# Relative bias and causal mask of near blocks: a product with exp(bias) on VectorE in place of bias matmuls

## The edit

The bias matmuls are gone, and the scores of near blocks start their banks themselves. The table is built once: the bias less its far value goes through Exp on ScalarE (ebx, into ebr), two matmuls with `anti` reverse it into banks 0 and 1 (flip), and VectorE copies it to EB in bf16 (eb). In each near step VectorE multiplies the 128 or 256 columns of both maps in pT by EB, in place (mul), and the value matmuls of such a step wait for that product, not for the exponential. The lists of all engines, the banks of the projections and the slots of two kinds of buffer are laid out anew; the loads of later weights wait for all units that read the buffer.

```diff
...
     "pe": (
-        "iiiiiiiiiiiiiiiiiiiiivvvvqkgiiiiiiiiiiiiiiiiiiiiivvvvqkgbabaqkvvvvbaRqkvvvvbababababababababababababasCsspgssppqsspCpsspkpsspkpsspCpsspkpssp"
...
+        "iiiiiiiiiiiiiiiiiiiiivvvvqkgiiiiiiiiiiiiiiiiiiiiivvvvqkgbabakvvvqkabvRvvqvbvbbabfbaabaabbaaababbabbaaasCsspgssppsqpssCppsskspkppssCpppsskspp"
...
-UNIT_BANKS = "45674567456745674567456745674567456745674567333333333333333333333333333333333333333333334536734567"
-TH_SLOTS = "0123012301230123012300123123010231230012132301230123130231023120"
-GATE_SLOTS = "0123203120312031"
+UNIT_BANKS = "64674565436745476535475763753763534753645357333333333333333333333333333333333333333333334576734567"
+TH_SLOTS = "0001131301231231232303203001321122121322001313123130101231033120"
+GATE_SLOTS = "0123203201301320"
...
+def near(i):
+
+    h, t, j = STEPS[i]
+    return (128, 256) if j == 4 * t - 1 else (0, 128) if j == 4 * t + 3 else (0, 256) if j >= 4 * t else None
...
+           "c": each("t_gc", each("gc", gates["act"])), "y": each("t_y", each("y", tc)), "l": [("lam",)], "x": [("ebx",)], "e": each("exp", range(len(STEPS))),
...
+    dve = {"0": [("setup",)], "1": [("eyes2",)], "2": [("lhsg",)], "3": [("gfar",)], "4": [("grow",)], "5": [("eb",)], "e": each("mul", [i for i in range(len(STEPS)) if near(i) is not None]), "6": [("lamq",)],
...
-    BT8 = A.alloc("BT8", [128, 4, 256], BF16)
-    anti = A.alloc("anti", [128, 128], BF16)
+    EB = A.alloc("EB", [128, 4, 256], BF16)
...
+    ebr = A.alloc("ebr", [128, 4, 256], BF16)
+    anti = A.alloc("anti", [128, 128], BF16)
...
         def scores(steps):
 
-            for i in steps:
-                if near(i) is not None:
-                    h = STEPS[i][0]
-                    lo, hi = near(i)
-                    wait_emptied(("scores", i))
-                    q.wait_ge("bt8", 1)
-                    for bank in plan.bank["scores", i]:
-                        e.matmul(ps[bank][:, 0:hi - lo], anti[:, :], BT8[:, h, lo:hi], start=True, stop=False, skip_group_check=True)
             for i in steps:
                 h, t, j = STEPS[i]
                 hs = h % 2
@@ -600,14 +595,17 @@
                 for c, bank in enumerate(plan.bank["scores", i]):
                     pr = slice(c * 64, (c + 1) * 64)
                     ins = e.matmul(ps[bank][:, 0:512 - c0], kT[hs][pr, j * 128:(j + 1) * 128], qT[hs][pr, t * 512 + c0:(t + 1) * 512],
-                                   start=near(i) is None, stop=True, skip_group_check=True)
+                                   start=True, stop=True)
                 ins.then_inc(signals["scores"], 1)
 
         def pv(i):
             h, t, j = STEPS[i]
             r = max(0, j - 4 * t)
             q.wait_ge("setup", 1)
-            q.wait_ge("exp", no["exp", i])
+            if near(i) is None:
+                q.wait_ge("exp", no["exp", i])
+            else:
+                q.wait_ge("mul", no["mul", i])
...
+        def flip():
+            wait_emptied(("flip",))
+            q.wait_ge("eyes2", 1)
+            q.wait_ge("ebx", 1)
+            for n in range(2):
+                ins = e.matmul(ps[n][:, :], anti[:, :], ebr[:, 2 * n:2 * n + 2, :].rearrange("p h c -> p (h c)"), start=True, stop=True)
+            ins.then_inc(signals["flip"], 1)
...
+            elif kind == "ebx":
+                q.wait_ge("bt_in", 16)
+                e.activation(out=ebr[:, :, :], in_=btf[:, :, :], func=AF.Exp).then_inc(signals["ebx"], 1)
...
-            elif kind == "bt8":
-                q.wait_ge("bt_in", 16)
-                q.wait_ge("eyes2", 1)
-                for h in range(4):
-                    ins = e.tensor_scalar(out=BT8[:, h, :], in0=btf[:, h, :], scalar1=8.0, scalar2=None, op0=ALU.mult)
-                ins.then_inc(signals["bt8"], 1)
+            elif kind == "eb":
+                q.wait_ge("flip", 1)
+                for n in range(2):
+                    ins = e.tensor_copy(EB[:, 2 * n:2 * n + 2, :].rearrange("p h c -> p (h c)"), ps[n][:, :])
+                ins.then_inc(signals["eb"], 1)
+            elif kind == "mul":
+                i, = a
+                lo, hi = near(i)
+                part = pT[i % 4][:, :, 0:hi - lo]
+                q.wait_ge("exp", no["exp", i])
+                q.wait_ge("eb", 1)
+                e.tensor_tensor(out=part, in0=part, in1=EB[:, STEPS[i][0], lo:hi].unsqueeze(1).to_broadcast([128, 2, hi - lo]),
+                                op=ALU.mult).then_inc(signals["mul"], 1)
...
-                    q.wait_ge("bt8", 1)
+                    q.wait_ge("eb", 1)
...
             elif what == "wab":
                 if n > 1:
-                    q.wait_ge("unit", no["unit", "a", n - 2, 3])
+                    q.wait_ge("unit", max(no["unit", w, n - 2, t] for w in ("a", "b") for t in range(4)))
                 e.dma_start(out=wab[n % 2][:, :, :], in_=wab_d[n]).then_inc(signals["wab_%d" % (n % 2)], 16)
             elif what == "wh":
                 if n > 1:
-                    q.wait_ge("unit", no["unit", "ga", n - 2, plan.last_ga[n - 2]])
+                    q.wait_ge("unit", max(no["unit", w, n - 2, t] for w in ("q", "k", "ga") for t in range(4)))
                 e.dma_start(out=wh[n % 2][:, :, :], in_=wh_d[n - 1]).then_inc(signals["wh_%d" % (n % 2)], 16)
...
```

More of the change, by code:

```diff
@@ L82 @@
     "pe": (
-        "iiiiiiiiiiiiiiiiiiiiivvvvqkgiiiiiiiiiiiiiiiiiiiiivvvvqkgbabaqkvvvvbaRqkvvvvbababababababababababababasCsspgssppqsspCpsspkpsspkpsspCpsspkpssp"
-        "spCpsspgsspppsspppssptspskpsspMpsspqpssppqsptspspsVpsspqpssppCsptsppsgsppsspqsspCpsspkpssptpspgssppsCpsskpsspkpsspCpspgpsspptspskpssMpsspqps"
-        "sppgpspsptspsVpsspqpsspqppssCpsstppgsspppqsspCsspkpsstppgssppsCpsskpsspkpsspCpspgpsspptspskpssMpsspqpssppgpspsptspsVpsspqpsspqppssCpsstppgsp"
-        "spcsspppssCpsscpsspstppsgpsspCsppcpsspcspsppCsspgpsspptspscpssppMspcspspgsspptspcVpccpcccctcctcmmmmmmmmmmoommoommmmmmoommoommmmmmmoommmoommm"
@@ L87 @@
-        "mmoommmmmoo"),
+        "iiiiiiiiiiiiiiiiiiiiivvvvqkgiiiiiiiiiiiiiiiiiiiiivvvvqkgbabakvvvqkabvRvvqvbvbbabfbaabaabbaaababbabbaaasCsspgssppsqpssCppsskspkppssCpppsskspp"
+        "ssCsppgsspspppssppspspspstpsskppMppssqsppsqsstpsppsVsspsspppqspCpptsspgspspspsqpssCsspkpspptspsgssppppCsspskpskppssCppssgppspptsspksspMpssqp"
+        "ppsgssppsptspsVsspsppqpsqsppCssptppssgpppssqppsCsskssptpssgpppspCsspsksppkspsCpsppgsspptpsskpsspMssppqspspgssppstspspVppssqppsqspsCspstppgps"
+        "sppscspppssCssppcspssptppssgspsCppcsspcsppppsCsspgsspptsspcsppppMsscpssppsgpssptcVccppcpcccctcctmmmmmmmmmomomoommmmmmomommoommmmmmomommommom"
@@ L88 @@
+        "mmmoommmmmoo"),
     "act": (
[L89 to L92, removed]
+        "vkvgkbvgvbvkbvkvbxbbbvbbbbbbbbbleeegeeSeeeekeekeeSeekeeeSeoooeSeeooogeeeeeeeekMeeeoooeeeeeeeLeReoooeyeegeyeeSeeeyekeeyeeSgeeoooeeekSekoooeee"
@@ L93 @@
+        "egeeekeeMeSeoooegeeeeeeLeoooReeeyeeyeegeeyeeeykeeSeSgeeoooeekeekoooeeegeeeeSkeeMeeSeoooegeeeeeeLoooeeReeyeeygeeyeceeeyeeSceeeoeooegeSecoooeS"
+        "eceeeSegeeeeceoMooeeceeegeeLRcoyooyccycccycccGGcGGGGGGGGGGGGGGGGQGGGGQNGQGQGGGNGGGNGGNGGGGGQNQGGNGGQGGNGQGGGGGNGGGGGQGGQGGNNGGQGGNQGGGGGGGGN"
+        "QGQGNGNGGGGGGGQZZQ"),
     "dve": (
-        "01vvqgvvqguu2q6v8vu34q7vvu5uuuuuuuuuuuuygqyyyrlodgsmrlofFdTsmfFMCCCqCqrloTdVsmfqFyrloTdAUsmgfFqAUAyUAUTgyrlodsmfyFrlodgTsmfFMCCCqCrlogdTsVmf"
@@ L95 @@
-        "FqrloqdysTAUmfgFAUAqUAUyTgyrlodsmfyFrlodgTsmfFMCCCqCrlogdTsVmfFqrloqdyTAUsmgfAUAUFcyAUcTgrloydsmcfFrlocdysmfgFTcMrloCCcdCCgsTmfFVcAUrloAccdU"
-        "AcTsmcUfFcTAUccccwWwWwWwWwWwWwWwWwWwWRijRhijhGDwWGDwWRijRhijhGDwWGDwWwWwWwWwWRijRhijhGDwWGDwWRijRhijhGDwWGDwWwWwWwWwWwWRijRhijhwWwWwWRijRhij"
-        "hwWwWwWwWwWRijRhijhHwWwWHwWwWwWRnzzijRnzijzEE"),
+        "0v1vqgvvuugvv2qq8v364uvquuuuuuu5uuu7uuuygqyeyeeeeeyeeroledsmrglfoFdTsmeeefCFeCeqCCrlqoMTedeVesemefqFrlyToAdsUmgqfyFAeAUTeUeeegAUeyerloeedsmf"
@@ L98 @@
+        "rlyodFgTesmefeeFMCeqCCrlgodeTeseVemCefqFroqldysmTAUgfAqAUUFyeeATeUeegeeyerelodsmfrlyoFgdTeesmeMeCCeqCfCrloFgdeeTeesmVfeqFrlqoydTAsUAmgfAcUey"
+        "eUeFAecUeTereelgeoydsmcfrFolcdysmfegTeFeeecCrColcdCMeeCgseTmVfFeecrAAolUUccdAccsmcTfFUATUcccwWcwwWWWwwwWWWwWwwWRwiRjWihWGwDRRijWwijhWwhGDWww"
+        "GDWjhGWwwRWWwRiDiwjhjGwWhGWDDRiRjWihwwjGWwDhWwWwWGwWRDwiRWijhWwwWjhwWRiwjRhiWwWwwWWjwhWRijRhijwWhHwWwHWwWwWRnizzjRnzizjEE"),
     "pool": (
-        "xxxxxxxxxxxxxxxxxxxx1xxxxYYYYoxQpoQpoQpSSSoYSQpYYoQpYoQpxoQpoSQSSYpSYYoQpYoQpoQpoSSSQSYpcYcoYQpcocQxYxpcocQpSSScoxcQcSpcccxxxxxxxxxxxmxxxxcc"
@@ L100 @@
-        "mccmmmmmmmmrrmmrrmmmmmmrrmmrrmmmmmmmrrGmDmmGDrrGmDmmGmDmrrmDmDmmmrZrZ"),
+        "xxx1xxxxxxxxxxxxxxxxxxxxxYYoQYpoYQpoQxpSSSoQpYSYoQpoQYYpoQpxSoQSYpSSoQpoYYYQpoQpoSSQSSYpcYocQpocQpxcYYoQxcpcxxSSScocQccpSxxxccxxcxmcmxmmxxmm"
+        "xmxxccxmxmrrmmrmmrmmmmmrmrmrmmrmmmmrmrmGmmrGDGmmDmrDGrmmDrmmmDmmDrZZr"),
     "sp": (
@@ L139, in pieces @@
           "s": each("scores", range(len(STEPS))), "p": each("pv", range(len(STEPS))), "t": each("tr", TILES), "m": each("mg", merge_units()),
-          "o": each("out", range(NTB))}
```

(23 more changed lines are left out.)

## The computation

```python
def diff_attention(q, k, v, lam, rel_bias):          # one block of 128 queries
    s = jnp.einsum('bqhcd,bkhcd->bhcqk', q_i, k).astype(jnp.float32) * scale  # (B,H,2,Q,S)
    bias = rel_bias.astype(jnp.float32)[t5_causal_bucket(q_pos, k_pos)]      # (Q,S,H)
    mask = k_pos[None, :] <= q_pos[:, None]                                  # (Q,S)
    s = jnp.where(mask, s + bias, -1e30)
    p = jax.nn.softmax(s, axis=-1)
    p = p[:, :, 0] - lam * p[:, :, 1]                                        # (B,H,Q,S)
    return jnp.einsum('bhqk,bkhe->bqhe', p.astype(v.dtype), v)

q, k, v, g_attn, glu, g_conv, gates = jnp.split(h @ w_in, SPLITS, axis=-1)
o = rms_norm(diff_attention(q, k, v, lam, rel_bias), subln_w) * (1.0 - lambda_init)
y_attn = (o * silu(g_attn)) @ w_attn_proj
u = layer_norm(causal_depthwise_conv(a * sigmoid(bgate), conv_w, conv_b))
y_conv = (silu(u) * silu(g_conv)) @ w_conv_proj + b_conv_proj
merged = sigmoid(gate_attn) * y_attn + sigmoid(gate_conv) * y_conv
return layer_norm(DEEPNORM_ALPHA * h + merged @ w_out)
```

## Where the time went without the edit

| what | us |
|---|---|
| time, median of 3 runs | 651.73 (651.46 to 651.82) |
| span of the profiled execution, slowest core | 648.1 |
| spans of all cores | 644.7 to 648.1 |
| TensorE matmuls busy | 593.0 (92%) |
| VectorE busy | 298.9 (46%) |
| ScalarE busy | 305.3 (47%) |
| GpSimd busy | 214.7 (33%) |

### Its profile

How to read it: one execution, slowest core, us unless ns; L and a number is a source line. 1 busy time by engine, 2 the same in 40 slices (tenths; PEclk the granted TensorE clock), 3 DMA queues, 4 the chain that set the end, 5 groups by cost and what they waited for, 6 DMA issues and landing times.

```text
span 648.1 us, 12391 instructions; the slowest of 8 cores (644.7 to 648.1 us)
## 1 busy us (share of the span) xinstructions
PE 593.0 (92%) x4223; PEld 310.2 (48%) x4282; DVE 298.9 (46%) x524; ACT 305.3 (47%) x462; POOL 214.7 (33%) x214
## 2 busy tenths in 40 slices
PE   3896999999999999899988986899999999999993
PEld 1342444454555555455544542344444444467771
DVE  1123321213666356635563676722266336634366
ACT  0221111367788778777886655322244233324442
POOL 8000000003162325222443437762222222227852
PEclk9998999999999999999999998899999999999997
DMA  8994272012301112121011434299123023112322
GB/s 110 169 154 73 62 135 36 12 51 53 77 16 40 49 37 55 43 52 43 1 40 31 73 61 97 43 165 212 36 97 131 32 66 122 74 29 82 145 90 83
DMA packets 28322, 48.27 MB, mean 74 GB/s; under 512 B 6079, under 2 KB 19812, under 8 KB 27876
## 3 DMA queue, kind: packets, MB, share of 16 engines
q0 software_dynamic: 9152, 19.93, 19.9%
q1 hardware_dynamic: 19108, 27.54, 13.8%
HBM read 50.13 MB, written 8.39 MB: 90 GB/s over the span
## 4 chain that ended last, share of the span: by engine, by line
PE 70%; DMA 8%; DVE 6%; issue 5%; POOL 4%; ACT 3%; SPq 2%; DVEq 0%; ACTq 0%; POOLq 0%
PE pd L509 43%; PE pd L673 8%; PE pd L622 8%; PE pd L564 5%; PE pd L602 5%; DMA xT<-xt 4%; DMA bcp<-b_conv_proj 2%; PE pd L592 2%; SPq L1233 1%; DMA wg<-w_gate 1%; DMA u<-upad 1%; POOL xT L1089 1%; DVE od L988 1%; ACT pT L742 1%; DVE th L825 1%
## 5 line engine op out<-in xcount | busy, mean ns | idle before, releaser
L742 ACT ACTIVATE pT<-pd 128x1024 bf16<-128x1024 f32 (+3 forms) x160 | 138.0, 901 | 37.7 <-PE pd L602 33.5
L509 PE MATMUL pd<-xT,wg 128*128 128x512 bf16 (+1 forms) x629 | 116.6, 336 | 1.5 <-DMA wg<-w_gate 0.9
L622 PE MATMUL pd<-vaug,pT 128*128 128x130 bf16 x1088 | 85.6, 221 | 2.6 <-ACT osb L751 1.7
L509 PEld LDWEIGHTS pd<-xT,wg 128*128 128x128 bf16 x640 | 62.5, 98 | 50.2 <-issue 1.4
L622 PEld LDWEIGHTS pd<-vaug,pT 128*128 128x128 bf16 x1088 | 65.2, 98 | 40.8 <-issue 31.3
L509 PE MATMUL pd<-xT,wh 128*128 128x512 bf16 x311 | 73.9, 379 | 8.3 <-DVE sga L825 3.2
L791 ACT ACTIVATE sg<-pd 128x512 f32<-128x512 f32 (+1 forms) x80 | 39.0, 508 | 87.2 <-PE pd L509 76.5
L1181 POOL TENSOR_TENSOR mergedT<-sg,sg 128x512 bf16<-128x512 f32 (+1 forms) x40 | 45.8, 1148 | 87.1 <-DVE sg L1013 87.1
L715 ACT ACTIVATE th<-pd 128x512 f32<-128x512 f32 x48 | 28.4, 599 | 75.9 <-PE pd L509 56.0
L509 PE MATMUL pd<-xT,wab 128*128 128x512 bf16 x251 | 58.1, 392 | 5.1 <-DVE vaug L891 4.7
L673 PE MATMUL pd<-wout,mergedT 128*128 128x512 bf16 x249 | 55.7, 379 | 0.5 <-POOL mergedT L1181 0.2
(11 more groups left out here) (121 smaller groups left out, 739.0 us busy)
## 6 DMA issues: line engine op xcount, KB each, us to landing
xres<-x SPq DMA_DIRECT2D x16, 512.0 KB, 3.5
y<-hres SPq DMA_DIRECT2D x14, 512.0 KB, 2.6
u<-upad SPq DMA_DIRECT2D x192, 33.8 KB, 1.9
wg<-w_gate POOLq DMA_DIRECT2D x8, 512.0 KB, 14.3
wh<-w_head POOLq DMA_DIRECT2D x3, 768.0 KB, 9.0
u<-upad SPq DMA_DIRECT2D x64, 33.7 KB, 1.9
xT<-xt POOLq DMA_DIRECT2D x8, 256.0 KB, 16.1
wab<-w_ab POOLq DMA_DIRECT2D x4, 512.0 KB, 16.7
```

The costliest lines, as they stand in the source:

```text
L509: ins = e.matmul(out, left(c), right(c), start=(c == 0), stop=(c == n - 1))
L622: ins = e.matmul(ps[own][:, col:col + 130], pT[i % 4][:, c, (rr - r) * 128:(rr - r + 1) * 128], vaug[:, j, h, :], start=(j == 0 and first) ...
L742: e.activation(out=pT[i % 4][:, :, 0:ncol], in_=src[:, :, 0:ncol], func=AF.Exp, scale=SCALE).then_inc(signals["exp"], 1)
```

## Expected

The prediction took TensorE to set the pace in the causal sweep; 651.7 us less 24.5 for the bias matmuls plus 5 for waits of the products gave 632 us, with 623 to 644 in eight of ten cases.

## On the chip

The edit saved 1.4% of the run time.

The kernel takes 642.73 us after (641.12 to 643.55) beside 651.78 before; the ratio of the times is 0.9862 (95% interval 0.9847 to 0.9877). It is faster by 9.0 us, where 19.7 us had been forecast. All times in this document are medians of runs in the chip's usual, fast state; one run each of two experiments (690.69 and 683.82 us) fell into a slower state and is left out.

What follows compares the result with a forecast made beforehand.

Steps and rivals of the forecast that it cites:

- TensorE sets the pace in the sweep: Causal sweep, 110 to 400 us: TensorE is busy 55.65 and 56.51 of 60 us in the full stretches.
- VectorE has room for the products: Sweep: VectorE, about 58% busy, has room on average for 76 added products of at most some 43 us.
- the main term: Sweep: the 152 bias matmuls hold TensorE's queue for 16.8 + 7.7 = 24.5 us, all on the path.
- the late stage: Late stage, where TensorE already runs 25.29 of 30 us at a clock of 0.83: claimed untouched by the change.
- The cross-check: Sweep timeline: 0.32 us per wide bias pair, 48 pairs make 15.4 us, close to their group's 16.8.
- The give-back of 5 us: Sweep: 5 us lost again to waits, as each product stands between an exponential and its value matmuls.
- the feared 0.4 us: Way to a slower kernel: 76 near steps each wait some 0.4 us longer for VectorE, 30 us, about 657 us.
- The forecast's 73% for VectorE: Sweep: with the products, VectorE's busy share rises from about 58% to some 73% of a shorter sweep.
- not 87: Sweep: ScalarE's busy share goes from 80% towards 87%.

## Review

### Why the prediction was wrong: the matmuls cost half of their busy time

The forecast was 632 us: the time before, less 24.5 us for the bias matmuls, plus 5 us for waits of the new products. Measured were 642.7 us. Right: the kernel became faster; TensorE sets the pace in the sweep; and VectorE has room for the products. Wrong: the size of the main term, and that the late stage would stay as it was. The sum also lacked the new order of items altogether; that its gains (3.4 us in the sweep, 2.9 at the start) and its loss (5.7 us in the merge) nearly cancel is luck.

- **The main cause: the removed matmuls held TensorE for some 12 to 15 us, not 24.5.** The forecast took the busy time of their two groups, 16.8 + 7.7 us. That time counts each matmul from its start to its end, 272 ns for 256 columns and 219 for 128, and so includes time in which a neighbour already runs. Read from the value matmuls to the score matmuls behind them, a wide pair moves these by 0.22 us and a narrow one by 0.11: 48 x 0.22 + 28 x 0.11 = 13.6 us, an estimate from three places. All of TensorE's busy time in the sweep fell by 11.6 us when the bias matmuls were left out of the kernel before, and by 14.6 when they were left out of the kernel in the new order (without products in both cases); it rose by 13.1 when each was issued twice in the kernel before, which made that kernel 11 us slower (651.57 to 662.62), not 24.5.
- **The cross-check used the wrong interval.** To confirm the 24.5 us the forecast took 0.32 us from the start of a bias pair to the score matmul behind it. But without the pair the score matmul starts 0.56 us after the first of eight value matmuls, while a bias matmul can start 0.46 us after it. That 0.1 us belongs to the score matmul with or without the pair, and only 0.22 of the 0.32 could be saved.
- **Two formulas of the Trainium skill agree with these numbers.** The Trainium skill, page "TensorE: Matmul & The Clock Gate", section "Single matmul latency", has (398 + N) / 2.4 ns for one matmul of N columns: 272 and 219 ns, as the trace shows. Its section "Back-to-back issue gap" has N / 2.4 + 2.5 ns from one isolated matmul to the next: 109 and 56 ns, so 0.22 and 0.11 us a pair, as the trace shows. For streams of weight loads and matmuls the same section gives some 81 ns at 128 columns; the narrow pairs, which do stand in a stream, measure 0.11 us for two, so here the isolated figure holds. The Trainium skill, page "Perfetto Trace Analysis", section "Identifying the Most-Contended Engine", calls matmul busy time no good measure of how close TensorE is to its roofline, because matmuls are pipelined. For the price of one group it was no good measure here either: 24.5 us for some 13.6.
- **Not all of that became time.** Without the bias matmuls the stretch from the first score matmul to the first merge matmul fell by 8.0 us in the old order (291.4 to 283.4) and by 10.9 in the new one (288.0 to 277.1). On one core of each kernel, TensorE's idle time in that stretch rose by 3.6 us in the old order (20.6 to 24.2) and by 3.6 in the new one (17.2 to 20.7). That idle time was not traced to one wait; its cause stays open.
- **The give-back of 5 us for waits of the products was twice what they cost.** Putting the products in, into the new order without bias matmuls, made the stretch 2.5 us longer (277.1 to 279.6). The products took 446 and 343 ns each, 30.5 us of VectorE in all, and only one value step waited for one of them for long (1.7 us), so the feared 0.4 us at each of the 76 near steps did not come. The 3.6 us of idle time above stand without any product, so they are not this term; that both together come near 5 us is luck. The forecast's 73% for VectorE is the share of a sweep of the old length; in a sweep 19.5 us shorter its own figures give some 78%. Measured were 68 and 71% in two stretches of 60 us, and ScalarE was busy there 80 and 79%, not 87.
- **The new order of items is a term that the sum did not have.** With the bias matmuls kept, the new order made the sweep 3.4 us shorter (291.4 to 288.0) and the merge 5.0 us longer (222.2 to 227.2); the kernel was 0.2% faster (0.9979, 0.9969 to 0.9988). It also shortened the start: up to the first score matmul the three kernels in the old order took 121.9 to 123.7 us and the four in the new one 119.0 to 120.2. In the old order TensorE waits there 2.9 to 6.0 us for a copy of the values by VectorE, on every core; in the new order this wait is gone, and one of 0.4 to 4.0 us for the weights of the convolution branch has come.
- **The late stage was called untouched, and lost 5.7 us.** This is the loss of the new order in the merge. In GpSimd's list the eight loads of the output weights now stood strewn among additions of the merge. The last was issued 1.7 us ahead of the first output matmul; TensorE waited up to 5.0 us, and behind these waits sixteen matmuls took 6.19 us in place of 3.62 at a granted clock of 0.57, close to the lower of the clock's two levels (1.2 of 2.4 GHz). With the eight loads put ahead of the additions, and nothing else changed, the merge took 222.8 us in place of 227.9 and the kernel 636.8 us in place of 642.7; as ratios to the kernel before, timed beside each, 0.9785 in place of 0.9862.

The measured sum by stages: 2.9 us gained up to the first score matmul, 11.8 from there to the merge, 5.7 lost behind it, 9.0 in all. By causes: the bias matmuls out, 10.9 us gained; the products in, 2.5 lost; the order of the sweep, 3.4 gained; the start, 2.9 gained; the late loads and the clock behind them, 5.7 lost. The size of the gain at the start is uncertain: that stretch differed by up to 6 us between the cores of one kernel.

### What to carry to other kernels

Price matmuls in a stream by how far they push the start of the next one, at a place where the same neighbours stand with and without them, and not by the busy time of their group: here that was 0.22 us a wide pair, not 0.35. Doubling the suspect is a second test of such a price, as another wait can cap what a removal gains: doubling made the sweep 11.3 us longer, where removal made it 8.0 us shorter in the same order. When lists of items are laid out anew, check in each engine's list what stands ahead of every load, as a load behind work that waits is issued late: here eight such loads cost some 5 us, nearly half of the gain in the sweep.

### What the hardware showed beyond that

Score matmuls, which use 64 rows for each of two maps, start 0.55 us after the first of eight value matmuls, where a 128-row bias matmul starts after 0.46. So some 0.1 us stands ahead of the score matmuls, with the bias pair or without it; whether the change to half the rows makes it was not tested. A product of 512 bf16 elements in SBUF took VectorE 446 ns in the mean, beside 689 ns for one of the same width that reads PSUM.
